# A gated decoder layer on eight cores: first loads, two raw projections, bias tables on GpSimd, a reordered cross stage and tail

## The edit

It issues the first three weights before the constants on GpSimd's queue and x before the positions; takes k and q of block 1 too from `x * gain`; applies the norm of blocks 0 and 1 after their k and q; builds the bias tables on GpSimd; moves fillings of the attention steps; puts the cross product `x_out` ahead of the filling's copies; leaves the last convolution block two banks for its filling; and in the tail lets VectorE do the final scaling of tiles 12 to 14, the last two of them behind the last tile.

```diff
+    xload(0)
     dma("sp", posi, pos_d, "pos")
-    xload(0)
+    dma("pool", w_kv, wkv_d, "w_kv")
+    dma("pool", w_q[0], wqg_d[0], "w_q0")
+    dma("pool", w_q[1], wqg_d[1], "w_q1")
     memset("pool", ones_f, 1.0)
...
-    dma("pool", w_kv, wkv_d, "w_kv", after=[xs[0][:, 2, :]])
-    dma("pool", w_q[0], wqg_d[0], "w_q0")
-    dma("pool", w_q[1], wqg_d[1], "w_q1")
...
     def build_bias(dst, qcols, kcol, halo):
-        ts("dve", d, posf[:, qcols:qcols + 128], posf[:, kcol:kcol + 1], ALU.subtract)
+        ts("pool", d, posf[:, qcols:qcols + 128], posf[:, kcol:kcol + 1], ALU.subtract)
...
-                ts("dve", dst[:, g, j * 128:(j + 1) * 128], dm, -8.0 * SLOPES[4 * g + j], ALU.mult)
+                ts("pool", dst[:, g, j * 128:(j + 1) * 128], dm, -8.0 * SLOPES[4 * g + j], ALU.mult)
...
-    def u_q0(c, src):
+    def u_q_raw(tg, c, src):
         b = next_pj()
         inproj(bank(b), w_q[c // 2], c % 2, src)
-        tt("dve", qT[0][:, c, :], bank(b), rstd[0], ALU.mult)
+        tt("dve", qT[tg][:, c, :], bank(b), rstd[tg], ALU.mult)
...
         else:
-            tt("dve", zf[t - 12], z, fg, ALU.mult)
             act(rsf[:, t:t + 1], ssq[:, t:t + 1], AF.Ln, bias=epsT[:, 0:1], scale=1.0 / D_MODEL)
             act(rsf[:, t:t + 1], rsf[:, t:t + 1], AF.Exp, scale=-0.5)
 
     def out_b(t):
         z = zbuf[t]
-        if t < 12:
-            stt("dve", z, z, rsf[:, t:t + 1], fg, ALU.mult, ALU.mult)
-        else:
-            act(z, zf[t - 12], AF.Copy, scale=rsf[:, t:t + 1])
+        stt("dve", z, z, rsf[:, t:t + 1], fg, ALU.mult, ALU.mult)
         dma("pool", out_d[t * 128:(t + 1) * 128, :], z, "out%d" % t, final=True)
...
-    def out_last(t, zb, between):
+    def out_last(t, zb):
...
             act(junk[:, lo:hi], z[:, lo:hi], AF.Square, accum_out=ssh[:, nh:nh + 1])
-            tt("dve", zf[3][:, lo:hi], z[:, lo:hi], fg[:, lo:hi], ALU.mult)
             if nh == 0:
                 act(ssh[:, 0:1], ssh[:, 0:1], AF.Identity, bias=epsT[:, 0:1], scale=1.0 / D_MODEL)
-                between()
+        for nh in range(2):
+            lo, hi = nh * 512, (nh + 1) * 512
+            tt("dve", zf[:, lo:hi], z[:, lo:hi], fg[:, lo:hi], ALU.mult)
...
-    xg = hT[2]
-    for kc in range(KC):
-        act(hT[0][:, kc, :], xs[0][:, kc, :], AF.Square)
-        ts("dve", xg[:, kc, :], xs[0][:, kc, :], ccol(C_GX + kc), ALU.mult)
-    rms_stats(0)
-    rms_apply(0, range(KC))
-    u_k0(xg)
-    for c in range(4):
-        u_q0(c, xg)
-    xload(1, after=[w_q[1]])
+    xg = [hT[2], hT[3]]
+
+    def raw(bi):
+        for kc in range(KC):
+            act(hT[bi][:, kc, :], xs[bi][:, kc, :], AF.Square)
+            ts("dve", xg[bi][:, kc, :], xs[bi][:, kc, :], ccol(C_GX + kc), ALU.mult)
+        rms_stats(bi)
+
+    raw(0)
+    u_k_raw(0, xg[0])
+    for c in range(4):
+        u_q_raw(0, c, xg[0])
+    rms_apply(0, range(KC))
+    u_v(0)
+    xload(1, after=[w_q[0]])
     for kc in range(KC):
         dma("sp", xh[:, kc, :], xT_d[kc, :, 0:HALO], "xh%d" % kc)
+    ts("dve", nhvB[:, 0:1], ccol(C_HV), -BIG, ALU.mult, BIG, ALU.add)
+    copy("pool", posf, posi)
+    build_bias(bias_cur, 128, 258, False)
+    build_bias(bias_halo, 0, 256, True)
     dma("pool", w_ga[0], wqg_d[2], "w_ga0", after=[xs[1][:, 4, :]])
     dma("pool", w_ga[1], wqg_d[3], "w_ga1")
-    u_v(0)
-    copy("dve", posf, posi)
-    ts("dve", nhvB[:, 0:1], ccol(C_HV), -BIG, ALU.mult, BIG, ALU.add)
-    build_bias(bias_cur, 128, 258, False)
-    build_bias(bias_halo, 0, 256, True)
+    build_bias(bias_prev, 128, 257, False)
     for c in range(4):
         ts("dve", esB[:, c * 128:(c + 1) * 128], ones_f, esink[:, c:c + 1], ALU.mult)
-    build_bias(bias_prev, 128, 257, False)
-    squares("act", hT[1], xs[1])
-    rms_stats(1)
+    raw(1)
+    u_k_raw(1, xg[1])
+    for c in range(4):
+        u_q_raw(1, c, xg[1])
     rms_apply(1, range(KC))
     squares("act", hTh, xh)
     stats(bank(next_pj(), 0, HALO), hTh, rstdh)
     normed(hTh, xh, C_GX, rstdh)
-    u_k(1)
+    u_halo()
     u_v(1)
-    u_halo()
-    u_q(1, 0)
     for c in range(4):
         u_ga(0, c, next_pj())
...
     fill = {
-        0: [lambda: u_q(1, 1)],
-        1: [lambda: u_q(1, 2)],
-        2: [lambda: u_q(1, 3), lambda: rms_stats(2)],
-        3: [],
-        4: [lambda: u_q(2, 0), lambda: u_k(2)],
-        5: [lambda: u_q(2, 1), lambda: u_v(2)],
-        6: [lambda: u_q(2, 2), lambda: rms_stats(3)],
+        1: [lambda: rms_stats(2)],
+        3: [lambda: u_k(2), lambda: u_v(2)],
+        4: [lambda: u_q(2, 0), lambda: rms_stats(3)],
+        5: [lambda: u_q(2, 1)],
+        6: [lambda: u_q(2, 2)],
...
+        if nx == NTG:
+            pj[0] = [6, 7]
...
             x_attend(H - 1)
+        if H > 1:
+            x_out(H - 2)
         for f in xfill[H]:
             f()
-        if H > 1:
-            x_out(H - 2)
...
     out_a(14, 6)
+    out_last(15, 4)
     out_b(13)
-    out_last(15, 4, lambda: out_b(14))
+    out_b(14)
```

More of the change, by code:

```diff
@@ L324, in build_program @@
     wout = [view(62976 + SLAB + s * SLAB, [KC, 512], BF) for s in range(2)]
-    zf = [view(k * 4096, [D_MODEL], F32) for k in range(4)]
+    zf = view(0, [D_MODEL], F32)
     junk = view(87552, [D_MODEL], BF)
@@ L520, in build_bias @@
         d, m1, dm, m2 = dtmp
-        ts("dve", d, posf[:, qcols:qcols + 128], posf[:, kcol:kcol + 1], ALU.subtract)
[L522 to L525, removed]
+        ts("pool", d, posf[:, qcols:qcols + 128], posf[:, kcol:kcol + 1], ALU.subtract)
+        ts("pool", m1, d, 0.0, ALU.is_lt, BIG, ALU.mult)
+        tt("pool", dm, m1, d, ALU.add)
+        ts("pool", m2, d, 128.0, ALU.is_ge, BIG, ALU.mult)
+        tt("pool", dm, dm, m2, ALU.add)
         if halo:
-            ts("dve", dm, dm, nhvB[:, 0:1], ALU.add)
+            ts("pool", dm, dm, nhvB[:, 0:1], ALU.add)
         for g in range(2):
             for j in range(4):
-                ts("dve", dst[:, g, j * 128:(j + 1) * 128], dm, -8.0 * SLOPES[4 * g + j], ALU.mult)
+                ts("pool", dst[:, g, j * 128:(j + 1) * 128], dm, -8.0 * SLOPES[4 * g + j], ALU.mult)
     def u_k(tg):
@@ L552, in u_halo, with u_k_raw @@
         copy("dve", vtok[:, 0, :], bank(b, 128, 256))
-    def u_k0(src):
+    def u_k_raw(tg, src):
         b = next_pj()
         inproj(bank(b), w_kv[:, :, 0:128], 0, src)
-        tt("dve", kT[:, HALO:HALO + TG], bank(b), rstd[0], ALU.mult)
-    def u_q0(c, src):
+        tt("dve", kT[:, HALO + tg * TG:HALO + (tg + 1) * TG], bank(b), rstd[tg], ALU.mult)
+    def u_q_raw(tg, c, src):
         b = next_pj()
         inproj(bank(b), w_q[c // 2], c % 2, src)
-        tt("dve", qT[0][:, c, :], bank(b), rstd[0], ALU.mult)
+        tt("dve", qT[tg][:, c, :], bank(b), rstd[tg], ALU.mult)
     def u_q(tg, c):
@@ L801, in out_last @@
             act(junk[:, lo:hi], z[:, lo:hi], AF.Square, accum_out=ssh[:, nh:nh + 1])
-            tt("dve", zf[3][:, lo:hi], z[:, lo:hi], fg[:, lo:hi], ALU.mult)
             if nh == 0:
                 act(ssh[:, 0:1], ssh[:, 0:1], AF.Identity, bias=epsT[:, 0:1], scale=1.0 / D_MODEL)
-                between()
+        for nh in range(2):
+            lo, hi = nh * 512, (nh + 1) * 512
+            tt("dve", zf[:, lo:hi], z[:, lo:hi], fg[:, lo:hi], ALU.mult)
         act(rsf[:, t:t + 1], ssh[:, 1:2], AF.Ln, bias=ssh[:, 0:1], scale=1.0 / D_MODEL)
         act(rsf[:, t:t + 1], rsf[:, t:t + 1], AF.Exp, scale=-0.5)
-        ts("dve", z[:, 512:1024], zf[3][:, 512:1024], rsf[:, t:t + 1], ALU.mult)
-        act(z[:, 0:512], zf[3][:, 0:512], AF.Copy, scale=rsf[:, t:t + 1])
+        ts("dve", z[:, 512:1024], zf[:, 512:1024], rsf[:, t:t + 1], ALU.mult)
+        act(z[:, 0:512], zf[:, 0:512], AF.Copy, scale=rsf[:, t:t + 1])
         dma("sp", out_d[t * 128:(t + 1) * 128, 512:1024], z[:, 512:1024], "out%d_1" % t, final=True)
@@ L888, in build_program @@
     post = {
[L889 to L892, removed]
+        1: [lambda: rms_apply(2, range(0, 4)), lambda: squares("pool", hT[3], xs[1]), load_mem],
+        2: [lambda: rms_apply(2, range(4, 8))],
+        5: [lambda: rms_apply(3, range(0, 4))],
+        6: [lambda: rms_apply(3, range(4, 8)), lambda: squares("pool", memn, memT), load_conv],
         10: [lambda: normed(memn, memT, C_GM, rm)],
```

## The computation

```python
h = rmsnorm(x, norm_g)                       # over 1024 channels
proj = h @ w_in                              # q, k, v, gates, conv in, cross q, merge gates
a = sliding_window_attention(q, k, v, pos)   # window 128, 8 query heads, 2 kv heads, ALiBi, sinks
y_attn = (a * silu(g_attn)) @ w_o_attn
c = conformer_conv(u_conv, ...)              # GLU, causal depthwise conv of width 31, LayerNorm, silu
y_conv = (c * silu(g_conv)) @ w_pw + b_pw
m = memory_cross_attention(q_cross, rmsnorm(mem, mem_norm_g), ...)   # 4 heads, 256 memory tokens
y_cross = (m * silu(g_cross)) @ w_o_cross
merged = g0 * y_attn + g1 * y_conv + g2 * y_cross       # g = sigmoid(merge)
out = rmsnorm(x + merged @ w_out, final_norm_g)
```

## The kernel as it stood

| what | value |
|---|---|
| time, median of 3 runs | 718.42 us (717.1 to 722.53) |
| the profiled execution | 717.49 us, span 715.9 us on its slowest core |
| TensorE matmul busy | 655.4 us (92%) |
| VectorE / ScalarE / GpSimd busy | 328.7 / 295.6 / 132.2 us |
| chain that ended last | TensorE 78%, VectorE 6%, ScalarE 5%, "issue" 4%, DMA 3% |
| TensorE busy, 0 to 18 us / 36 to 45 us | 4.69 us / 4.08 us |
| TensorE busy, 340 to 400 us | 45.48 us of 60 |
| granted clock, 36 to 45 / 45 to 54 / 380 to 400 / 400 to 420 us | 0.52 / 0.72 / 0.91 / 0.83 |
| DMA share, 9 to 18 / 18 to 27 / 27 to 36 us | 1.01 / 0.62 / 1.01 |

### Profiler output for the unedited kernel

How to read it: one execution, slowest core, us unless ns; L and a number is a source line. 1 busy time by engine, 2 the same in 40 slices (tenths; PEclk the granted TensorE clock), 3 DMA queues, 4 the chain that set the end, 5 groups by cost and what they waited for, 6 DMA issues and landing times.

```text
span 715.9 us, 11116 instructions; the slowest of 8 cores (712.3 to 715.9 us)
## 1 busy us (share of the span) xinstructions
PE 655.4 (92%) x3536; PEld 286.6 (40%) x3536; DVE 328.7 (46%) x522; ACT 295.6 (41%) x495; POOL 132.2 (18%) x166
## 2 busy tenths in 40 slices
PE   2869999999999999997787699999999999999994
PEld 0333343444444444442233244444444444444441
DVE  3782646646135354563433333334444444444445
ACT  4225656575337365464555422221222222222226
POOL 5449000000000000112122311112222122222211
PEclk9969999999999999999999799999999999999998
DMA  8896673005533323599300093201023000610003
GB/s 181 180 241 148 88 118 59 1 1 93 117 90 71 81 61 95 114 169 168 66 1 0 8 127 44 65 25 60 30 89 117 32 30 34 197 65 31 21 9 147
DMA packets 29287, 58.54 MB, mean 82 GB/s; under 512 B 3760, under 2 KB 18352, under 8 KB 27440
## 3 DMA queue, kind: packets, MB, share of 16 engines
q0 software_dynamic: 9056, 29.36, 22.1%
q1 hardware_dynamic: 20032, 28.22, 14.1%
q10 hardware_dynamic: 144, 0.26, 0.1%
HBM read 62.09 MB, written 8.39 MB: 98 GB/s over the span
## 4 chain that ended last, share of the span: by engine, by line
PE 78%; DVE 6%; ACT 5%; issue 4%; DMA 3%; SPq 2%; POOL 1%; DVEq 0%; ACTq 0%; POOLq 0%
PE psum L369 70%; PE psum L372 8%; ACT arena L390 5%; DVE arena L393 3%; SPq L420 2%; DVE arena L414 2%; POOL arena L393 1%; DMA arena<-wkv 1%; DMA arena<-xT 1%; DVE arena L410 1%; DVE arena L402 1%; DMA arena<-arena 1%; DVE arena L404 0%; DVEq L185 0%; ACT L390 0%
## 5 line engine op out<-in xcount | busy, mean ns | idle before, releaser
L369 PE MATMUL psum<-arena 128*128 128x512 bf16 (+3 forms) x2832 | 598.7, 370 | 46.8 <-DVE arena L393 21.4
L369 PEld LDWEIGHTS psum<-arena 128*128 128x128 bf16 x2832 | 264.5, 99 | 378.5 <-issue 95.3
L390 ACT ACTIVATE arena<-psum 128x512 bf16<-128x512 f32 (+1 forms) x244 | 135.2, 596 | 206.4 <-PE psum L369 162.9
L393 DVE TENSOR_TENSOR arena<-psum,arena 128x512 f32<-128x512 f32 (+2 forms) x138 | 103.0, 748 | 154.1 <-PE psum L369 107.7
L390 ACT ACTIVATE arena<-arena 128x512 f32<-128x512 f32 (+7 forms) x155 | 100.1, 659 | 132.2 <-DVE arena L393 98.3
L393 POOL TENSOR_TENSOR arena<-arena 128x512 f32<-128x512 f32 (+5 forms) x103 | 105.3, 1034 | 212.3 <-DVE arena L410 134.2
L393 DVE TENSOR_TENSOR arena<-arena 128x512 f32<-128x512 f32 (+4 forms) x91 | 57.8, 646 | 40.5 <-ACT arena L390 32.4
L414 DVE CAST arena<-psum 128x512 bf16<-128x512 f32 (+2 forms) x59 | 37.9, 656 | 67.1 <-PE psum L369 37.0
L372 PE MATMUL psum<-arena 128*32 128x512 bf16 (+1 forms) x704 | 62.9, 381 | 3.3 <-ACT arena L390 0.9
L410 DVE SCALAR_TENSOR_TENSOR arena<-psum,arena 128x512 f32<-128x512 f32 (+2 forms) x52 | 37.0, 712 | 56.2 <-PE psum L369 49.0
L390 ACT ACTIVATE arena<-psum,arena 128x512 bf16<-128x512 f32 (+4 forms) x58 | 35.6, 646 | 49.5 <-PE psum L372 31.8
(11 more groups left out here) (13 smaller groups left out, 13.2 us busy)
## 6 DMA issues: line engine op xcount, KB each, us to landing
arena<-win POOLq DMA_DIRECT2D x11, 1024.0 KB, 8.5
arena<-xT SPq DMA_DIRECT2D x32, 256.0 KB, 6.3
arena<-xtok SPq DMA_DIRECT2D x16, 512.0 KB, 4.3
out<-arena POOLq DMA_DIRECT2D x15, 512.0 KB, 3.0
arena<-arena SPq DMA_DIRECT2D x96, 67.5 KB, 2.0
arena<-wo POOLq DMA_DIRECT2D x3, 1024.0 KB, 21.3
arena<-arena SPq DMA_DIRECT2D x32, 67.4 KB, 2.0
arena<-wqg POOLq DMA_DIRECT2D x4, 512.0 KB, 10.4
```

The costliest lines, as they stand in the source:

```text
L369: P.add("pe", lambda e: e.matmul(out, lhsT=lhsT, rhs=rhs, start=start, stop=stop), reads=[lhsT, rhs], writes=[out])
L390: P.add("act", lambda e: e.activation(out=out, in_=in_, func=func, **kw), reads=rd, writes=wr)
L393: P.add(eng, lambda e: e.tensor_tensor(out=out, in0=in0, in1=in1, op=op), reads=[in0, in1], writes=[out])
```

## Measured

The kernel now needs 2.4% more time.

The changed kernel took 737.2 us (median of 4 runs, 736.93 to 738.77) against 720.47 us before (4 runs, 717.1 to 723.08, three of them those of the table before): 1.0239 times the time before, 95% interval 1.0186 to 1.0293. All ratios in this document compare undisturbed runs with each other, so they need not be the quotient of two medians. The profiled execution took 737.12 us, its slowest core 735.5 us (before: 715.9).

What follows compares the result with a forecast made beforehand. TensorE was taken to bound the kernel from attention to the merge, with the change acting elsewhere. Start +3.5 us, cross stage -3.5 and tail +1.8 gave about +2 us: 720.5 us, range 713 to 727.

Steps and rivals of the forecast that it cites:

- The start: Before attention: norms exposed behind q evacuations, attention near 67 us instead of 61; +3.5 us after the fillings' return.
- The fillings: Attention steps: they lose 24 filling matmuls, half hidden before; about 2.7 us come back.
- The cross stage: Steps with two copies: moving the product from behind them saves about 0.6 us in each of six steps; -3.5 us.
- The tail: Kernel end: last tile's scaling perhaps 0.5 us earlier, but two scalings of 1.28 us follow before their stores; +1.8 us.
- The strongest way to slower: TensorE at half clock in both new gaps: start costs 9 us, time 728 us; chance of slower 0.20.

## Review

### Why the prediction was wrong

The prediction was 720.5 us, no change within 1%, as a sum of a slower start (+3.5 us with the fillings), a faster cross stage (-3.5) and a longer tail (+1.8). The kernel took 737.2 us, 1.0239 times the time before. The step that failed is the start with the fillings: up to the convolution the kernel lost 26.4 us, not 3.5.

The main cause of the loss: on VectorE, which runs in program order, the norms of blocks 0 and 1 and of the halo were put behind the evacuations of q (the instructions that take q's products out of PSUM), and these wait for TensorE; TensorE in turn needs the norms next. It waited 17.1 us for them before the first attention score, where it had waited 2.7. With the norms alone moved ahead of the evacuations again, the kernel took 725.25 us, 12.0 less, and TensorE's waits for norms in the start were gone. The second cause is the new order of the fillings in the attention: with the fillings and norms of blocks 2 and 3 alone put back in their old steps it took 730.63 us, with both changes undone 713.83 us. A kernel with the old start and fillings and the new cross stage and tail took 712.86 us, so these two causes hold practically all that was lost.

- **The start, said to bring attention to 67 us instead of 61.** The mechanism was named: the norms exposed behind the evacuations, at about 5 us for block 0 and 7.5 for block 1 with the halo. The size was wrong: the first score came at 82.67 us (62.11 before). Block 0's norm was sized right (5.38 us), but three terms were short. First, k of block 0 was expected at about 19 us although x shares the DMA with the weights; the last piece of x landed at 22.6 us, q of block 0 was done at 33.9 instead of 30, and k and q of block 1 at 55.9 instead of 50. With the issue of the first weights put back alone the kernel took 733.89 us, 3.3 less. Second, the norms of block 1 and the halo were sized by the kernel before at 7.5 us; they took 14.0, because the halo norms took turns with GpSimd's squares of block 2. The squares had met these norms in the kernel before too, but there it was GpSimd that waited. Third, halo, v and gates took 12.5 us after that (70.2 to 82.7) where 9.5 were counted; the granted clock was 0.50 from 63 to 72 us, the half level of 1.2 GHz, after TensorE's wait of 7.1 us, and 1.00 from 45 to 54 us. How much of this term the clock took, no run shows.
- **The fillings, said to give back 2.7 us.** This step had the wrong sign: the attention took 5.8 us longer with 24 fewer filling matmuls. Steps 0 to 2, which lost the matmuls, did become shorter (15.2 us instead of 16.9), but step 3, with k and v of block 2, waited 4.18 us for a norm queued behind step 2. The prediction counted matmuls and did not ask when their input is ready. With the other fillings in their old steps the attention took 104.5 us, against 106.1 before the change: the 24 matmuls were worth about 1.7 us, and the rest of the difference is the new order of the others. With the norms of the start moved ahead as well, no wait for a norm is left in the attention.
- **The cross stage, said to gain 3.5 us.** Right in its mechanism and too small. In the steps with copies it was right: from the first GpSimd product to the twelfth it took 56.57 us instead of 59.81, 3.2 less. Missed were the last three steps, where pieces of the merge stand as fillings in place of copies. Before, their multiply waited up to 5.77 us for ScalarE's sigmoid, the product stood behind it, and TensorE behind the product. Timeline before:

```profile
397.37 0.75 DVE L410 SCALAR_TENSOR_TENSOR arena<-psum,arena 128x512 f32<-128x512 f32 x1 [5.77 <-ACT arena L390]
398.04 0.68 DVE L393 TENSOR_TENSOR arena<-psum,arena 128x512 bf16<-128x512 f32 x1
...
398.87 3.61 PE L369 MATMUL psum<-arena 128*128 128x512 bf16 x16 [2.18 <-DVE arena L393]
```

  From the twelfth product to the last it took 20.92 us instead of 26.61. With less idle time the granted clock also kept up there (0.66 in 390 to 395 us and 0.50 in 405 to 410 us before, a single 0.66 in 425 to 430 us after). In all, the stretch from the convolution to the tail became 10.9 us shorter (9.1 in the median of the eight cores); with the cross stage and tail alone changed it was 8.6 in that median.
- **The tail, said to lose 1.8 us.** The scaling of the last tile did come 0.55 us earlier, as forecast at 0.5, and the last store was issued 2.1 us later, counted from the addition of tile 12. Not counted: this last store is a full tile on GpSimd's queue, 1.2 us behind another, and from its issue to the end it took 5.3 us, where the half tile of before, on ScalarE's queue, took 3.3 (712.61 to 715.9). Which of these differences costs the 2.0 us, no run shows. The tail lost 4.1 us.
- **The range.** The strongest way to slower was put at 728 us, from a half clock in both gaps. The half clock came, but the loss was mostly waits, and the errors of the start and the fillings both went one way.

### What to carry to other kernels

Read an in-order engine as a line: before moving work in it, ask what stands ahead of it, what that waits for, and which engine needs the moved work next. A filling is free only when its inputs are ready before its step; count when they are ready, not only how many matmuls it has. The few irregular steps at the end of a stage can hold more than all the regular ones (here 5.7 us against 3.2), so price those by themselves.

### What the runs showed of the hardware

VectorE and GpSimd held each other up by whole instructions, and it was not always the same one that waited. In one execution of the changed kernel, the eight small halo norms on VectorE took 8.4 us on a core where GpSimd squared block 2 at the same time (core 6), and 2.2 us on a core where the squares came later (core 0). In the kernel before, the first square also fell into the norms, on all eight cores; there the halo norms kept their 2.2 us, and the square waited (5.4 us on core 4, against 1.0 alone). Groups by shape, last columns busy time and mean ns, after on cores 6 and 0, then before on core 4:

```profile
L410 DVE SCALAR_TENSOR_TENSOR arena<-arena 128x128 bf16<-128x128 f32 x8 | 8.4, 1123 | 0.0
...
L410 DVE SCALAR_TENSOR_TENSOR arena<-arena 128x128 bf16<-128x128 f32 x8 | 2.2, 339 | 0.0
```

```profile
L410 DVE SCALAR_TENSOR_TENSOR arena<-arena 128x128 bf16<-128x128 f32 x8 | 2.2, 343 | 0.0
...
L393 POOL TENSOR_TENSOR arena<-arena 128x512 bf16<-128x512 f32 x1 | 5.4, 5398 | 10.3 <-DMA arena<-xT 10.3
```

On core 6 the norms followed each other by 1.05 us, the time of one GpSimd square (8.49 us for eight). The cores of the changed kernel without the meeting (0, 2, 5) reached the first score at 76.7 to 77.4 us, the other five at 81.4 to 83.7. The Trainium skill, "SBUF — State Buffer", section "Who interferes with whom", says that a VectorE instruction with two inputs in SBUF contends with a GpSimd instruction that reads SBUF, and that the pair of ports is held for the whole instruction; the 1.05 us spacing agrees. The runs show more than this: in the kernel before, a waiting square let a whole run of VectorE's instructions pass; and with the norms of the start moved ahead, one VectorE norm of block 2 took 4.84 us while GpSimd ran eight squares in one go (5.05 us). What decides between taking turns and waiting out a run, no run shows.

The weight loads in flight on GpSimd's queue passed x. The two q weights, issued from 2.3 to 3.4 us, landed at a median of 14.3 us after their issue, so near 17 us, when x, issued from 1.5 us on, had three of its eight pieces there (at 5.5, 11.7 and 15.6 us); the eighth came at 22.6. The DMA share was 0.99 and 1.00 from 9 to 27 us.

A bias-table instruction took 0.45 to 0.66 us on GpSimd and 0.22 to 0.29 us on VectorE, and still belonged on GpSimd in this order: back on VectorE, the kernel took 750.63 us.
